# A two-layer MoE trunk on one core: block ends without GpSimd's drain, first gathers and first weight splits moved into the routing stage

## The chip, the cores and the metric

The program runs on one NeuronCore of a Trainium2 chip. Its engines work side by side and meet through semaphores only: TensorE (PE, and PEld for its weight loads), VectorE (DVE), ScalarE (ACT), GpSimd (POOL) and SyncE (SP), which here only issues DMAs. The metric is the device time of one execution in microseconds, lower is better.

## The reference, cut to what matters

1024 tokens of width 1024 pass through an attention mixer, a mixture of experts (MoE), a state-space mixer and a second MoE. The change touches the MoE, which runs twice (layer 0 and layer 1):

```python
def hierarchical_moe(h, w_group, b_group, w_router, b_router, w_gate, w_up, w_down):
    # top-1 group of 4, top-2 experts of the 8 in it; 32 experts, D = 1024, D_EXPERT = 512
    g_prob = softmax(t @ w_group + b_group)
    e_val, e_idx = top_k(in_group_logits, 2)
    ...
    # every expert's tokens are padded to blocks of 128 rows; row_tok says which token a row holds
    def expert_block(args):
        toks, gts, e = args
        xb = t[toks]
        hid = silu(xb @ w_gate[e]) * (xb @ w_up[e])
        return (hid @ w_down[e]) * gts
    y_rows = lax.map(expert_block, ...)
    y = zeros.at[row_tok].add(y_rows)
```

All of it is float32. The kernel keeps the precision by splitting each operand into a high and a low part and adding three products (`split_product`, lines 174 to 176).

## The kernel before

The kernel is a row of stages. Each is one `Block`: a program per engine, then an end at which all engines wait for each other (line 155 in the profile: every engine drains, then POOL collects their signals and releases them). Most stages then free the semaphores of earlier ones on POOL (line 150), which no other engine waits for. There are twelve such block ends.

A MoE layer is two stages in a row. `plan_stage` (from line 2108) normalizes the tokens, stores them to `HN` in DRAM, computes the router's logits and then, on DVE in one long chain of small steps (each waits for the one before), picks the experts and works out which token goes to which row: `M.tokens` (line 2384), `M.rows` (2386) and the list of experts `M.plan`. PE helps with small matmuls (L2224, L2228, L2233). SP meanwhile loads the first six pieces of expert weights, 1 MB each, into `moes_raw` (line 2918). ACT's last work in this stage are two exponentials (L2260). POOL only clears three buffers at its start.

`expert_stage` (from line 2387) takes the experts in rounds of two blocks of 128 rows. A block's weights are six pieces of 128x2048: two of gate, two of up, two of down, twelve pieces a round. For every piece ACT writes the high part `w_high` (`high`, L2602), DVE the low part `w_low` = raw minus high (`low`, L2673), PE multiplies (L174 to L176), and SP loads the next piece into a raw buffer as soon as `w_low` frees it (L2438, six raw buffers; the split parts have four). Before the rounds the stage has a head: POOL gathers the tokens of the first two blocks into `xg` with two indirect DMAs (L2480), PE turns each (L2585) into `py`, ACT and DVE split what is turned (L2660, L2733), and PE does ten transposes that nobody reads (L182) to stay warm. ACT and DVE put the first three pieces between these steps: piece 0, x of block 0, piece 1, x of block 1, piece 2. In the rounds POOL gathers the next tokens (L2462 to L2465) and scatters the results to `Y` (L2471 to L2475). At the end SP waits for the last scatter, issues the loads of the first rows of `Y` (L2455, `y_in`) and goes to the block's end. What follows is `ssd_project_stage` after layer 0 and `combine_stage` after layer 1; both begin by adding `Y` to `X` (L1544, L2784).

The lines that set this order in the head are, on ACT, DVE and POOL:

```python
            high(0, 0)
            for a in range(2):
                act.wait_ge(x_turned, 2 * (a + 1) + PRIMED)
                nc.scalar.activation(xh[a][:, :, :], turned_first(a), ACT.Copy).then_inc(x_high, 2)
                high(0, 1 + a)
...
            for a in range(2):
                nc.gpsimd.indirect_dma_start(out=xg[a][:, :], out_offset=None, in_=K.HN[:, :], ...
```

Of the kernel before, what the change touches and what calls it, by code (L numbers as in the profile page):

```python
# [18 lines left out]
F32R = mybir.dt.float32r  # L19
ALU = mybir.AluOpType  # L20
ACT = mybir.ActivationFunctionType
AX = mybir.AxisListType

P = 128
# [34 lines left out]
RAW_SLOTS, SPLIT_SLOTS = 6, 4  # L59
# [65 lines left out]
class Stage:  # L125
# [21 lines left out]
    def block(self, clear=True):  # L147

        if clear and Stage.spent:
            self.nc.clear_and_free_semaphores(Stage.spent)  # L150
            Stage.spent = []
        return self.ctx.enter_context(self.nc.Block())
# [11 lines left out]
def bits(x):  # L164

    return x.bitcast(F32)
# [1941 lines left out]
def plan_stage(nc, K, A, layer, M, first_weights):  # L2108
# [6 lines left out]
    with Stage(nc, f"plan{layer}") as st:  # L2115
# [30 lines left out]
        wr_loaded, fold_ok, lt_clear, mean, root, rstd_ok = (st.sem(n) for n in (  # L2146
            "wr_loaded", "fold_ready", "logits_cleared", "mean", "root", "rstd_ok"))
# [22 lines left out]
        @block.gpsimd  # L2170
        def _(pool):
            nc.gpsimd.memset(lt[P // 4:P // 2, :], 0.0).then_inc(lt_clear, 1)  # L2172
            pool.wait_ge(lt_clear, 1)
            for a in range(2):
                nc.gpsimd.memset(M.xg[a][:, :], 0.0).then_inc(cleared, 1)
            pool.wait_ge(cleared, 2)

# [59 lines left out]
        def _(act):  # L2237
# [22 lines left out]
            nc.scalar.activation(ex[:, :], ex[:, :], ACT.Exp).then_inc(expd, 1)  # L2260

        @block.vector
        def _(dve):
# [95 lines left out]
            for h in range(2):  # L2359
# [25 lines left out]
                                   op1=ALU.add)  # L2385
            step(V.tensor_scalar(M.rows[:, :], ptab, float(NO_ROW), None, ALU.add))
def expert_stage(nc, K, A, layer, M):
# [7 lines left out]
    with Stage(nc, f"moe{layer}") as st:  # L2395
        wh, wl = ([st.sb(f"{n}{j}", [P, PIECE], F32R) for j in range(SPLIT_SLOTS)] for n in ("w_high", "w_low"))
# [16 lines left out]
        cleared, owners, planned = (st.sem(n) for n in ("cleared", "owners", "planned"))  # L2413
# [44 lines left out]
        def _(pool):  # L2458
# [10 lines left out]
            def scatter(i, a):  # L2469
                pool.wait_ge(stored[a], i * 16 + 16)  # L2470
                nc.gpsimd.tensor_copy(back[a][:, :], M.rows[:, bass.ds(i * 2 + a, 1)]).then_inc(ready[a], 1)  # L2471
                pool.wait_ge(ready[a], i + 1 + PRIMED)
                pool.wait_ge(y_kept, i * 2 + a + 1 + PRIMED)
                nc.gpsimd.tensor_tensor(spare[:, 2 + a:3 + a], back[a][:, :], back[a][:, :], ALU.add)
                nc.gpsimd.indirect_dma_start(out=Y[:, :], out_offset=bass.IndirectOffsetOnAxis(ap=back[a][:, :], axis=0),  # L2475
                                             in_=y[a][:, :], in_offset=None, bounds_check=2 * S - 1, oob_is_err=False).then_inc(stored[a], 16)


            for a in range(2):
                nc.gpsimd.indirect_dma_start(out=xg[a][:, :], out_offset=None, in_=K.HN[:, :],  # L2480
                                             in_offset=bass.IndirectOffsetOnAxis(ap=M.tokens[:, a:a + 1], axis=0),
                                             bounds_check=S - 1, oob_is_err=False).then_inc(gathered[a], 16)
# [16 lines left out]
            for a in range(2):  # L2499
                scatter(n, a)  # L2500
                pool.wait_ge(gathered[a], n * 16 + 32)
            pool.nop()
# [92 lines left out]
        def _(act):  # L2595
# [61 lines left out]
            high(0, 0)  # L2657
            for a in range(2):
                act.wait_ge(x_turned, 2 * (a + 1) + PRIMED)
                nc.scalar.activation(xh[a][:, :, :], turned_first(a), ACT.Copy).then_inc(x_high, 2)  # L2660
                high(0, 1 + a)
# [5 lines left out]
        def _(dve):  # L2667
# [62 lines left out]
            low(0, 0)  # L2730
            for a in range(2):
                dve.wait_ge(x_high, 2 * (a + 1) + PRIMED)
                nc.vector.tensor_tensor(xl[a][:, :, :], turned_first(a), bits(xh[a][:, :, :]), ALU.subtract).then_inc(x_low, 2)  # L2733
                low(0, 1 + a)
# [157 lines left out]
def moe_layer(nc, K, A, layer):  # L2892
    M = Names()
    with Stage(nc, f"moes{layer}") as st:
        M.raw = [st.sb(f"raw{j}", [P, PIECE]) for j in range(RAW_SLOTS)]
        M.raw_loaded = [st.sem(f"raw_loaded{j}") for j in range(RAW_SLOTS)]
        M.plan, M.upto = st.sb("plan", [P, 1 + NBLK], I32), st.sb("upto", [P, NE])
# [127 lines left out]
```

## Time and profile before

| what | value |
|---|---|
| device time, median of 3 runs | 2784.25 us (2784.13 to 2786.8) |
| span of the profiled execution, first to last instruction | 2785.1 us |
| TensorE busy | 2641.9 us, 95% of the span |
| VectorE, ScalarE, GpSimd busy | 67%, 58%, 19% |
| mean granted TensorE clock | 0.973 of 2.4 GHz |
| plan stage, layer 0 and layer 1 | 617.66 to 660.93, 2109.94 to 2153.57 us |
| expert stage, layer 0 and layer 1 | 660.93 to 1254.38, 2153.57 to 2748.20 us |

The stages' ends are the times at which the barrier of line 155 lets ScalarE go. The profile was taken on one execution, and the page gives no time for it other than its span, which lies 0.85 us above the median and inside the range of the runs. TensorE is the busy engine nearly everywhere; what is of interest are the short stretches in which it stands still, at the heads of the stages.

### The profile page before, as it was taken

To read this page: it belongs to the slowest core of one execution; us is meant where nothing else is said; L and a number is where in the kernel's file an instruction comes from. 1 tells how busy PE (TensorE), PEld (TensorE's weight loads), DVE (VectorE), ACT (ScalarE), POOL (GpSimd) and SP (SyncE) were. 2 spreads that over 40 slices of the span, in tenths; PEclk is the share of its full clock that TensorE was granted. 3 is DMA by queue.
4 is the path that set the end of the run, shared out by engine and by line. 5 is a ranking of instruction groups with operands and counts; after the bars stand their busy time and mean duration, and the time that the engine had idled before them with its cause. 6 is when DMAs were issued, how large, how long until landed. Compare 5 with 4: busy or idle time off the path is not lost. (4 is left out here: it accounts for less than half of the span.)

```text
span 2785.1 us, 40185 instructions
## 1 busy us (share of the span) xinstructions
PE 2641.9 (95%) x13841; PEld 2134.9 (77%) x13841; DVE 1865.7 (67%) x2201; ACT 1609.6 (58%) x2036; POOL 542.5 (19%) x464
## 2 busy tenths in 40 slices
PE   8999999897999999987999999998998999999993
PEld 7887667675888888876788887877885788888882
DVE  6326666536888888876572542785335788888896
ACT  4225555424888888865331232883212888888883
POOL 0000000001344444420000000441000333444440
PEclk9999999998999999998999999999999999999997
DMA  4315110026999999966242324883114899999996
GB/s 155 97 50 182 40 47 24 31 76 235 371 381 378 387 388 384 382 257 205 72 123 69 121 88 139 311 295 136 46 38 158 327 392 380 374 379 380 380 374 240
DMA packets 238390, 619.22 MB, mean 222 GB/s; under 512 B 31977, under 2 KB 76545, under 8 KB 238145
## 3 DMA queue, kind: packets, MB, share of 16 engines
q1 hardware_dynamic: 206992, 558.88, 55.4%
q0 software_dynamic: 19136, 33.61, 3.2%
q10 hardware_dynamic: 12144, 25.17, 2.5%
q8 instruction: 74, 1.21, 0.2%
q14 instruction: 44, 0.35, 0.0%
HBM read 567.08 MB, written 86.13 MB: 235 GB/s over the span
## 5 line engine op out<-in xcount | busy, mean ns | idle before, releaser
L2673 DVE TENSOR_TENSOR moe_w_low<-moes_raw,moe_w_high 128x2048 fp32r<-128x2048 f32 x384 | 865.0, 2286 | 131.8 <-ACT moe_w_high L2602 131.7
L2602 ACT ACTIVATE moe_w_high<-moes_raw 128x2048 fp32r<-128x2048 f32 x384 | 721.5, 1914 | 49.9 <-PEq L155 36.1
L2462 POOL COPY moe_pick<-moes_tokens 128x1 int32 (+1 forms) x64 | 103.1, 1612 | 594.5 <-PE moe_px L2515 585.1
L174 PE MATMUL moe_py<-moe_w_high,moe_h_high 128*128 128x512 f32 x512 | 209.4, 409 | 0.0
L174 PE MATMUL moe_pg<-moe_w_high,moe_x_high 128*128 128x512 f32 x512 | 204.7, 400 | 0.0
L174 PE MATMUL moe_pu<-moe_w_high,moe_x_high 128*128 128x512 f32 x512 | 204.4, 399 | 0.0
L176 PE MATMUL moe_py<-moe_w_high,moe_h_low 128*128 128x512 f32 x512 | 201.1, 393 | 0.0
L176 PE MATMUL moe_pg<-moe_w_high,moe_x_low 128*128 128x512 f32 x512 | 201.1, 393 | 0.0
L176 PE MATMUL moe_pu<-moe_w_high,moe_x_low 128*128 128x512 f32 x512 | 200.8, 392 | 0.0
L175 PE MATMUL moe_py<-moe_w_low,moe_h_high 128*128 128x512 f32 x512 | 199.5, 390 | 0.0
L175 PE MATMUL moe_pg<-moe_w_low,moe_x_high 128*128 128x512 f32 x512 | 199.2, 389 | 0.0
L175 PE MATMUL moe_pu<-moe_w_low,moe_x_high 128*128 128x512 f32 x512 | 199.0, 389 | 0.0
L2172 POOL MEMSET plan_lt<- 32x1024 f32 x2 | 1.9, 943 | 824.4 <-POOLq L155 824.4
L935 ACT ACTIVATE att_pr<-att_pr,att_nmx 128x256 f32<-128x256 f32 (+7 forms) x128 | 99.2, 775 | 109.1 <-DVE att_nmx L892 108.2
L174 PE MATMUL sproj_pm<-ssd_high,sproj_w_high 128*128 128x512 f32 x384 | 149.9, 390 | 0.0
L176 PE MATMUL sproj_pm<-ssd_high,sproj_w_low 128*128 128x512 f32 x384 | 149.5, 389 | 0.0
L175 PE MATMUL sproj_pm<-ssd_low,sproj_w_high 128*128 128x512 f32 x384 | 149.4, 389 | 0.0
L1358 ACT ACTIVATE pre<-sproj_pm 128x512 f32<-128x512 f32 x48 | 28.7, 598 | 165.0 <-PE sproj_pm L176 165.0
L2475 POOL DMA_INDIRECT Y<-moe_y,moe_back x64 | 115.4, 1803 | 22.5 <-issue 22.5
L176 PEld LDWEIGHTS moe_pg<-moe_w_high,moe_x_low 128*128 128x128 f32 x512 | 96.2, 188 | 22.5
L176 PEld LDWEIGHTS moe_pu<-moe_w_high,moe_x_low 128*128 128x128 f32 x512 | 96.1, 188 | 22.5
L176 PEld LDWEIGHTS moe_py<-moe_w_high,moe_h_low 128*128 128x128 f32 x512 | 96.1, 188 | 22.4
(442 smaller groups left out, 6110.6 us busy)
## 6 DMA issues: line engine op xcount, KB each, us to landing
moes_raw<-in_w_gate SPq DMA_DIRECT2D x128, 1024.0 KB, 7.5
moes_raw<-in_w_up SPq DMA_DIRECT2D x128, 1024.0 KB, 7.7
moes_raw<-in_w_down SPq DMA_DIRECT2D x128, 1024.0 KB, 8.2
XC<-pre SPq DMA_DIRECT2D x24, 512.0 KB, 5.1
Z<-sproj_z SPq DMA_DIRECT2D x32, 256.0 KB, 2.3
scan_z<-Z SPq DMA_DIRECT2D x32, 256.0 KB, 5.6
YS<-scan_y ACTq DMA_DIRECT2D x32, 256.0 KB, 5.7
y_first<-YS SPq DMA_DIRECT2D x16, 512.0 KB, 3.8
```

The lines of the kernel that those rows point to most:

```text
L174: nc.tensor.matmul(out, lh, rh, start=start, stop=False)
L175: nc.tensor.matmul(out, lh, rl, start=False, stop=False)
L176: return nc.tensor.matmul(out, ll, rh, start=False, stop=stop)
L935: nc.scalar.activation(pr[r][:, 0:w], pr[r][:, 0:w], ACT.Exp, bias=nmx[:, r:r + 1], scale=-1.0, accum_out=den[:, r:r + 1]).then_inc(exped, 1)
L1358: nc.scalar.activation(u[i % 2][:, LEFT + h * HALF:LEFT + (h + 1) * HALF], pm[v % BANKS][:, :], ACT.Copy).then_inc(evicted, 1)
L2172: nc.gpsimd.memset(lt[P // 4:P // 2, :], 0.0).then_inc(lt_clear, 1)
L2462: nc.gpsimd.tensor_copy(pick[a][:, :], M.tokens[:, bass.ds(b, 1)]).then_inc(picked[a], 1)
L2475: nc.gpsimd.indirect_dma_start(out=Y[:, :], out_offset=bass.IndirectOffsetOnAxis(ap=back[a][:, :], axis=0), in_=y[a][:, :], in_offset=None ...
L2602: nc.scalar.activation(wh[c % SPLIT_SLOTS][:, :], M.raw[j][:, :], ACT.Copy).then_inc(w_high, 1)
L2673: nc.vector.tensor_tensor(wl[j][:, :], M.raw[c % RAW_SLOTS][:, :], bits(wh[j][:, :]), ALU.subtract).then_inc(w_low, 1)
```

## The change

It has four parts.

1. Every block ends with `no_gpsimd_drain=True`: POOL no longer drains before it collects the signals. In the expert stage POOL waits for its two last scatters and its own last steps by semaphore instead (`stored`, `touched`).
2. The two first gathers move from the head of the expert stage to POOL's end of the plan stage, where POOL waits for `M.tokens` (a new semaphore `tokens_ready`) and for the stores to `HN`.
3. The high parts of the first three pieces (`FIRST = 3`) move to ACT's end of the plan stage, and their low parts move from DVE to POOL, in the plan stage ahead of the gathers. The buffers for them are allocated outside both stages.
4. In the head of the expert stage ACT and DVE lose these three pieces.

```diff
-        return self.ctx.enter_context(self.nc.Block())
+        return self.ctx.enter_context(self.nc.Block(no_gpsimd_drain=True))
...
             pool.wait_ge(cleared, 2)
+            for c in range(FIRST):
+                pool.wait_ge(M.w_high, c + 1 + PRIMED)
+                nc.gpsimd.tensor_tensor(M.wl[c][:, :], M.raw[c][:, :], bits(M.wh[c][:, :]), ALU.subtract).then_inc(M.w_low, 1)
+            pool.wait_ge(M.w_low, FIRST + PRIMED)
+            for a in range(RING):
+                pool.wait_ge(stored[a], 16 * (NT // RING))
+            pool.wait_ge(tokens_ok, 1)
+            for a in range(2):
+                nc.gpsimd.indirect_dma_start(out=M.xg[a][:, :], out_offset=None, in_=K.HN[:, :],
+                                             in_offset=bass.IndirectOffsetOnAxis(ap=M.tokens[:, a:a + 1], axis=0),
+                                             bounds_check=S - 1, oob_is_err=False).then_inc(M.gathered[a], 16)
...
             nc.scalar.activation(ex[:, :], ex[:, :], ACT.Exp).then_inc(expd, 1)
+            for c in range(FIRST):
+                act.wait_ge(M.raw_loaded[c], 16)
+                nc.scalar.activation(M.wh[c][:, :], M.raw[c][:, :], ACT.Copy).then_inc(M.w_high, 1)
...
-                                   op1=ALU.add)
+                                   op1=ALU.add).then_inc(tokens_ok, 1)
...
-        wh, wl = ([st.sb(f"{n}{j}", [P, PIECE], F32R) for j in range(SPLIT_SLOTS)] for n in ("w_high", "w_low"))
+        wh, wl = (x + [st.sb(f"{n}{j}", [P, PIECE], F32R) for j in range(FIRST, SPLIT_SLOTS)] for n, x in (("w_high", M.wh), ("w_low", M.wl)))
...
-                nc.gpsimd.tensor_tensor(spare[:, 2 + a:3 + a], back[a][:, :], back[a][:, :], ALU.add)
+                nc.gpsimd.tensor_tensor(spare[:, 2 + a:3 + a], back[a][:, :], back[a][:, :], ALU.add).then_inc(touched, 1)
...
-            for a in range(2):
-                nc.gpsimd.indirect_dma_start(out=xg[a][:, :], out_offset=None, in_=K.HN[:, :],
-                                             in_offset=bass.IndirectOffsetOnAxis(ap=M.tokens[:, a:a + 1], axis=0),
-                                             bounds_check=S - 1, oob_is_err=False).then_inc(gathered[a], 16)
...
                 pool.wait_ge(gathered[a], n * 16 + 32)
+            for a in range(2):
+                pool.wait_ge(stored[a], n * 16 + 32)
+            pool.wait_ge(touched, n * 2 + 2)
             pool.nop()
...
-            high(0, 0)
             for a in range(2):
                 act.wait_ge(x_turned, 2 * (a + 1) + PRIMED)
                 nc.scalar.activation(xh[a][:, :, :], turned_first(a), ACT.Copy).then_inc(x_high, 2)
-                high(0, 1 + a)
...
-            low(0, 0)
             for a in range(2):
                 dve.wait_ge(x_high, 2 * (a + 1) + PRIMED)
                 nc.vector.tensor_tensor(xl[a][:, :, :], turned_first(a), bits(xh[a][:, :, :]), ALU.subtract).then_inc(x_low, 2)
-                low(0, 1 + a)
```

POOL from the plan stage's start into the expert stage, before (the row of L155 is the plan block's end):

```order
L2172 MEMSET plan_lt 32x1024
L2175 MEMSET moes_xg 128x1024 x2
L155 UNCONDITIONAL_BRANCH
L2457 UNCONDITIONAL_BRANCH
L2417 TENSOR_LOAD moes_plan
L2417 ISA x2
L2480 DMA moes_xg<-HN,moes_tokens 128x1024 x2
L2483 MEMSET moe_unused 128x4
```

The same place on POOL in the changed kernel:

```order
L2172 MEMSET plan_lt 32x1024
L2175 MEMSET moes_xg 128x1024 x2
L2179 ISA
L2179 TENSOR_TENSOR moes_w_low<-moes_raw,moes_w_high 128x2048 x3
L2185 DMA moes_xg<-HN,moes_tokens 128x1024 x2
L155 UNCONDITIONAL_BRANCH
```

The two gathers have moved ahead of the block's end, and three subtractions of 128x2048 stand before them in the same queue.

DVE from the last steps of the plan into the expert stage's head, before:

```order
L2384 SCALAR_TENSOR_TENSOR moes_tokens<-plan_lg,plan_second 128x48
L2386 TENSOR_SCALAR moes_rows<-plan_lg 128x48
L155 UNCONDITIONAL_BRANCH
...
L2729 CAST moes_plan<-moe_sg 128x16
L2673 TENSOR_TENSOR moe_w_low<-moes_raw,moe_w_high 128x2048
L2733 TENSOR_TENSOR moe_x_low<-moe_py,moe_x_high 128x1024
L2673 TENSOR_TENSOR moe_w_low<-moes_raw,moe_w_high 128x2048
L2733 TENSOR_TENSOR moe_x_low<-moe_py,moe_x_high 128x1024
L2673 TENSOR_TENSOR moe_w_low<-moes_raw,moe_w_high 128x2048
```

The same place on DVE in the changed kernel:

```order
L2398 SCALAR_TENSOR_TENSOR moes_tokens<-plan_lg,plan_second 128x48
L2400 TENSOR_SCALAR moes_rows<-plan_lg 128x48
L155 UNCONDITIONAL_BRANCH
...
L2739 CAST moes_plan<-moe_sg 128x16
L2742 TENSOR_TENSOR moe_x_low<-moe_py,moe_x_high 128x1024 x2
```

The three subtractions of weight pieces are gone from DVE's head, and the two splits of the tokens follow each other. ACT's head loses its three copies of 128x2048 (L2602) in the same way; they stand behind the second exponential of the plan.

## Rows read from the trace of the kernel before

**Rows 1.** Windows view, expert stage 0: busy us of PE, PEld, DVE, ACT, POOL; clock, DMA.

```profile
676.00:1245.00 569.00, 569.00 (x2676) 469.33 (x2675) 498.36 (x315) 485.11 (x376) 222.71 (x185) 1.00 0.97 369
```

**Rows 2.** Timeline, PE, head of expert stage 0: start, us, instruction, idle before and releaser.

```profile
667.13 1.97 PE L2585 MATMUL moe_py<-consts,moes_xg 128*128 128x128 f32 x8 [7.34 <-DMA moes_xg<-HN,moes_tokens]
673.02 1.97 PE L2585 MATMUL moe_py<-consts,moes_xg 128*128 128x128 f32 x8 [3.93 <-DMA moes_xg<-HN,moes_tokens]
...
676.39 0.48 PE L174 MATMUL moe_pg<-moe_w_high,moe_x_high 128*128 128x512 f32 x1
```

**Rows 3.** The same, head of expert stage 1.

```profile
2165.90 1.97 PE L2585 MATMUL moe_py<-consts,moes_xg 128*128 128x128 f32 x8 [4.77 <-DMA moes_xg<-HN,moes_tokens]
...
2169.65 0.77 PE L174 MATMUL moe_pg<-moe_w_high,moe_x_high 128*128 128x512 f32 x1
```

**Rows 4.** Timeline, DVE: the step that writes the tokens in plan 0.

```profile
660.16 0.21 DVE L2384 SCALAR_TENSOR_TENSOR moes_tokens<-plan_lg,plan_second 128x48 int32<-128x48 f32 x1
```

**Rows 5.** Timeline, DVE: the tokens of plan 1.

```profile
2152.81 0.21 DVE L2384 SCALAR_TENSOR_TENSOR moes_tokens<-plan_lg,plan_second 128x48 int32<-128x48 f32 x1
```

**Rows 6.** Timeline, POOL: the two first gathers of layer 0.

```profile
662.64 1.16 POOL L2480 DMA_INDIRECT moes_xg<-HN,moes_tokens  x1 [41.63 <-issue]
664.11 2.94 POOL L2480 DMA_INDIRECT moes_xg<-HN,moes_tokens  x1 [0.30 <-issue]
```

**Rows 7.** View of line L2480, window 660 to 668: landing of these two gathers.

```profile
DMA to landing us min/median/max: 4.4/6.7/8.9
```

**Rows 8.** Timeline, ACT: its last work in plan 0, its first in expert stage 0.

```profile
643.73 0.21 ACT L2260 ACTIVATE plan_ex<-plan_ex 128x8 f32<-128x8 f32 x1 [4.38 <-DVE plan_ex L2324]
661.82 1.91 ACT L2602 ACTIVATE moe_w_high<-moes_raw 128x2048 fp32r<-128x2048 f32 x1 [17.89 <-PEq L155]
```

**Rows 9.** Timeline, SP: it issues the first two pieces in plan 0.

```profile
628.12 2.22 SPq L2918 DMA_DIRECT2D moes_raw<-in_w_gate  x2
```

**Rows 10.** View of line L1896, POOL in the scan: duration ns min/median/max.

```profile
L1896 POOL TENSOR_TENSOR scan_y<-scan_yi,scan_z x32: 1260/1275/2197, 1746.4 to 1902.8; 128x512 f32<-128x512 f32 x32
```

**Rows 11.** View of line L1902, another POOL operation of the scan, likewise.

```profile
L1902 POOL TENSOR_TENSOR scan_state<-scan_state,heads x24: 1042/1042/1044, 1745.4 to 1893.7; 128x512 f32<-128x512 f32 x24
```

**Rows 12.** Timeline, all engines, in the scan: DVE and POOL side by side.

```profile
1775.26 1.22 DVE L1842 TENSOR_TENSOR scan_W<-scan_dec,scan_cbm 128x1024 f32<-128x1024 f32 x1
...
1775.42 2.19 POOL L1896 TENSOR_TENSOR scan_y<-scan_yi,scan_z 128x512 f32<-128x512 f32 x1 [0.93 <-DVE scan_yi L1862]
```

**Rows 13.** Timeline, POOL in expert stage 0, two operations on one column.

```profile
710.46 2.15 POOL L2471 COPY moe_back<-moes_rows 128x1 int32 x1
712.70 2.13 POOL L2474 TENSOR_TENSOR moe_spare<-moe_back 128x1 int32<-128x1 int32 x1
```

**Rows 14.** Timeline, DVE at the same time.

```profile
710.28 4.49 DVE L2673 TENSOR_TENSOR moe_w_low<-moes_raw,moe_w_high 128x2048 fp32r<-128x2048 f32 x2 [1.09 <-ACT moe_w_high L2602]
```

**Rows 15.** Timeline, DVE in plan 0, steps that read two SBUF tensors, first to last.

```profile
646.24 0.19 DVE L2337 CUSTOM_DVE_ANT_0 plan_diag<-plan_more,consts 128x32 f32<-128x32 f32 x1
...
648.98 0.88 DVE L2348 TENSOR_TENSOR plan_prod<-plan_choice,plan_cum 128x256 f32<-128x256 f32 x2
...
658.18 0.17 DVE L2373 TENSOR_TENSOR weight<-weight,plan_ex 128x8 f32<-128x8 f32 x1
```

**Rows 16.** View of line L155 (block end) around the end of expert stage 0: durations in ns.

```profile
L155 POOLq DRAIN  x1: 6692/6692/6692, 1247.5 to 1247.5; - x1
...
L155 SPq DRAIN  x1: 123/123/123, 1251.7 to 1251.7; - x1
```

**Rows 17.** Timeline behind that block end.

```profile
1254.46 0.39 SPq L1213 DMA_DIRECT2D gain<-in_w_in_ssd  x1
...
1258.63 1.33 ACT L1339 ACTIVATE sproj_gate_high<-gain,vecs 128x512 fp32r<-128x512 f32 x2 [2.68 <-DMA gain<-in_w_in_ssd]
```

**Rows 18.** Timeline behind the end of expert stage 1.

```profile
2749.17 2.69 DVE L2784 SCALAR_TENSOR_TENSOR X<-consts,weight,X 128x1024 f32<-128x1024 f32 x2 [15.79 <-DMA consts<-Y]
```

**Rows 19.** View of line L155 over the whole run: POOL's drains, durations in ns.

```profile
L155 POOLq DRAIN  x12: 34/40/6692, 0.7 to 2749.2; - x12
```

More of the change, by code:

```diff
@@ L58 @@
 PIECE = D * DE // P // 2
-RAW_SLOTS, SPLIT_SLOTS = 6, 4
+RAW_SLOTS, SPLIT_SLOTS, FIRST = 6, 4, 3
 KIND_OF = ('gate', 'gate', 'up', 'up') * 2 + ('down',) * 4
@@ L2145, in plan_stage @@
         ptab, pfirst = lg[0][:, 0:NBLK], lg[1][:, 0:NE]
-        wr_loaded, fold_ok, lt_clear, mean, root, rstd_ok = (st.sem(n) for n in (
-            "wr_loaded", "fold_ready", "logits_cleared", "mean", "root", "rstd_ok"))
+        wr_loaded, fold_ok, lt_clear, mean, root, rstd_ok, tokens_ok = (st.sem(n) for n in (
+            "wr_loaded", "fold_ready", "logits_cleared", "mean", "root", "rstd_ok", "tokens_ready"))
         rows, turned, kept, by_expert, lt_ok, logits = (st.sem(n) for n in (
@@ L2412, in expert_stage @@
         picked, ready = M.picked, M.ready
-        cleared, owners, planned = (st.sem(n) for n in ("cleared", "owners", "planned"))
+        cleared, owners, planned, touched = (st.sem(n) for n in ("cleared", "owners", "planned", "touched"))
         block = st.block(clear=False)
@@ L2896, in moe_layer @@
         M.raw_loaded = [st.sem(f"raw_loaded{j}") for j in range(RAW_SLOTS)]
+        M.wh, M.wl = ([st.sb(f"{n}{j}", [P, PIECE], F32R) for j in range(FIRST)] for n in ("w_high", "w_low"))
         M.plan, M.upto = st.sb("plan", [P, 1 + NBLK], I32), st.sb("upto", [P, NE])
```

## The prediction

> **What bounds the kernel now.** First the windows view of an expert stage: TensorE is busy for all of 569.00 us at the full granted clock, while VectorE has 498.36 and ScalarE 485.11 [rows 1]. The two expert stages are 1188 of 2785 us and are TensorE's, so nothing inside them moves the time; what moves it is when TensorE's unbroken run begins, and what comes between two stages. So read the timeline at the head. In layer 0 TensorE turns block 0's tokens at 667.13, waits 3.93 us for the second gather, turns block 1 at 673.02, and starts the first expert product at 676.39, 3.37 us later [rows 2]. From 2165.90 to 2169.65 it is 3.75 us in layer 1 [rows 3]. Both waits are for gathers. What they depend on are the tokens, which VectorE's chain finishes at 660.16 + 0.21 = 660.37 and 2152.81 + 0.21 = 2153.02 [rows 4, 5]. From tokens to first product it is 16.0 us in layer 0 and 16.6 in layer 1. That the tokens come out of one chain on VectorE, with every other engine waiting, is the second thing to see: a microsecond added to this chain is a microsecond of the kernel.
>
> **The gathers moved.** Before, the first gather starts at 662.64, 2.27 us after the tokens (block end, reading the plan), the second at 664.11 and takes 2.94 instead of 1.16 [rows 6]; they land 4.4 and 8.9 us after their start [rows 7]. Issued straight behind the tokens, the first starts some 0.6 us after them (0.30 us of issuing stands between the two gathers, the rest for the semaphore), lands at +0.6 + 4.4 = +5.0, and is turned by +7.0 (1.97 us, rows of L2585). The second starts 1.5 us after the first, and if it is as quick lands at +6.5, before its turn. The first product follows 3.4 us after the start of that turn, at +10.4 in layer 0 and, with 3.75, at +10.8 in layer 1. So 16.0 - 10.4 = 5.6 and 16.6 - 10.8 = 5.8 us are saved, **11.4 us** together, if the tokens are as early as now. If the second gather still needed 8.9 us, it would land at +11.0 and the saving would be 1.6 in layer 0; I take the quick one, since part of the 8.9 is the 2.94 us of its own issue beside a VectorE subtraction that is gone from there.
>
> **The first three pieces.** In VectorE's and ScalarE's heads these six operations cost nothing once x is what is last. On ScalarE the copies fall into 17.89 us without work, which begin at 643.73 + 0.21 = 643.94 [rows 8]; the pieces were asked for from 628.12 [rows 9]. At 1.91 us each the high parts are there at 645.9, 647.8 and 649.7: free of charge. Pieces 3 and later are split in the head as the head frees up; 569 us over 2676 products is 0.21 us each [rows 1], so twelve products per piece are 2.6 us and three ready pieces cover 7.7, while piece 3 takes 1.91 us on ScalarE and 2.28 on VectorE. Free too.
>
> **GpSimd's three subtractions.** GpSimd's operation on two tensors of 128x512 takes 1.26 us at least [rows 10], another kind 1.04 [rows 11]. Four times as many columns give 4.2 to 5.0; with a fixed part that isn't repeated I take 4.5, so 13.5 us in a row from 645.9, to 659.4. That would be 1 us ahead of the tokens, and the whole would be free, if nobody disturbed anybody. The trace says that they do. The scan's GpSimd operation of 1.26 us takes 2.19 when it starts at 1775.42, within VectorE's L1842 (1775.26 to 1776.48), which reads two SBUF tensors: it ends 1.13 us after VectorE's, as if it had begun there [rows 12]. In the expert stage a copy of one column on GpSimd that begins at 710.46 ends at 712.61, when VectorE's subtraction ends, although VectorE goes on at once with the next; the one after it waits again, to 714.83 [rows 13, 14]. So the two engines take turns, one whole operation at a time, and whoever waits is served next. No row shows VectorE waiting for a long GpSimd operation: none of its two-tensor operations begins within one. That cost lies between nothing and the full 13.5 us. I take it as the turns make it, the nearest reading of these rows.
>
> In the plan VectorE's steps that read two SBUF tensors run from L2337 at 646.24 to L2373 at 658.18, seventeen of them, 7.1 us in all; between 646.24 and L2348 at 648.98 the steps read PSUM and need no turn [rows 15]. GpSimd takes its first turn at 645.9 and holds it to 650.4: VectorE stands from 646.24, **4.2 us**. GpSimd's second turn runs from 650.6 to 655.1; VectorE gets through its PSUM steps and stands at 653.15, **1.9 us**. It does the first half of L2348, GpSimd takes the third turn, VectorE stands for all of it, **4.5 us**. Tokens come 10.6 us later, in either layer: **+21.2 us**. With 4.2 us an operation it is 9.7, with 5.0 it is 12.1.
>
> The Trainium skill speaks against this part of the change. "SBUF — State Buffer", section "Who interferes with whom", says that a VectorE instruction with two SBUF inputs and a GpSimd instruction that reads SBUF exclude each other for a whole instruction, and that the order of issue decides who blocks. The rows agree for GpSimd's side (2.19 us instead of 1.26); no row here shows the other. By the rule the sum is the one above, without it the rival "no stall" below.
>
> **The drains.** At the end of expert stage 0 GpSimd's drain takes 6692 ns from 1247.5, to 1254.2, while SP, the next latest, is through at 1251.7 + 0.12 [rows 16]. Without it the release comes at about 1252.0, 2.3 us sooner. What is late next is the weight load issued at 1254.46, for which ScalarE waits until 1258.63 [rows 17]. It moves up by 2.3, but queues behind 1 MB of `Y` rows that is under way; **-1.8 us** (bounds 0 and -2.4). At the end of expert stage 1 VectorE waits until 2749.17 not for the release but for the rows of `Y` [rows 18], whose load SP issues before its own drain, and from there it is busy: **0**. Of the twelve drains the median is 40 ns [rows 19]; the other ten are worth nothing.
>
> **Sum.** The profiled span is 2785.1, the median 2784.25, so differences are put on the median: -11.4 + 21.2 - 1.8 = +8.0, **2792.3 us**, rounded to 2792. With 4.2 and 5.0 us per subtraction it is 2790.5 and 2795.3.
>
> **Rivals.**
> - *No stall: the kernel is faster.* VectorE goes on while a GpSimd operation is under way, and GpSimd loses little. The tokens stay at 660.4: -11.4 - 1.8, **2771**. For it: no row shows VectorE stalled, and GpSimd has a slack of 1 us. Against it: GpSimd is held for VectorE's whole operation, and a door that one side holds so is odd if the other doesn't. It decides if VectorE's chain has no gap behind 646.2.
> - *GpSimd gives way: no change.* VectorE is never held, GpSimd's three operations stretch by VectorE's 7.1 us, from 645.9 to 666.5. As they stand ahead of the gathers in GpSimd's queue, these start 6.1 us late although the tokens are there: 2 x 6.1 - 11.4 - 1.8 = -1.0, **2783**. For it: the rows show only GpSimd waiting. Against: it would have to be interrupted within an operation.
> - *GpSimd keeps its turn for all three.* If its next operation begins before VectorE is let in (the pieces are ready by 649.7), VectorE stands from 646.24 to 659.4, 13.2 us: 26.4 - 11.4 - 1.8 = +13.2, **2797.5**. For it: the operations are back to back in one queue. Against: the copy of rows 13 gave way after one.
> - *The move of the gathers brings less*, since the second one stays slow beside the weight loads: up to 4 us more per layer on any of these.
>
> **How the numbers follow.** Turns 0.42, all three kept 0.22, no stall 0.22, gives way 0.14. The forecast is the first. No stall alone is more than 2 in 10, so the range reaches down to it, and up to the case in which all three are kept: 2770 to 2799. The forecast's own range is 2788 to 2796. A difference of 0.2% (5.6 us) is about what a measurement of this kernel can tell from none. Slower by more: most of the first case and all of the second, 0.60. Same: the last case, and the low end of the first, 0.18. Faster: 0.22.
>
> **What would show it.** Steps of VectorE between 646 and 656 with gaps or durations of 2 to 4.5 us beside `moes_w_low` on GpSimd, three of them per layer; L2398 at about 671 instead of 660. If the steps have their old 0.17 to 1.2 us and GpSimd's operations take 4.5, it is "no stall"; if GpSimd's take 6 or more, it "gives way". The first product should stand 10.4 us behind the tokens, and the release of expert stage 0 4.4 us after GpSimd's last scatter begins, not 6.8. I am wrong if VectorE's chain isn't touched, or if a GpSimd operation of 128x2048 is far from 4.5 us.

## The result, and the profile after

The changed kernel takes 2795.97 us (median of 8 runs, 2787.71 to 2800.35) against 2784.27 (8 runs, 2783.59 to 2786.8). The ratio is 1.0031 with a 95% interval of 1.0021 to 1.0040: slower by 8.6 us, between 5.8 and 11.1. That is the ratio times the time before; the two medians lie 11.7 apart, and the runs of the changed kernel spread by 12.6. The profiled execution took 2791.88 us, its span is 2790.0. The forecast was 2792.

**The plan's chain.** The timeline of VectorE in plan 0 of the changed kernel (start, us, instruction; the plan begins 0.5 us earlier than in the kernel before, and L2301, L2351 and L2362 are the steps that were L2287, L2337 and L2348):

```profile
645.12 0.18 DVE L2300 TENSOR_SCALAR plan_more<-plan_more 128x32 f32<-128x32 f32 x1
645.34 4.42 DVE L2301 TENSOR_SCALAR plan_more<-plan_more 128x32 f32<-128x32 f32 x1
649.80 4.43 DVE L2351 CUSTOM_DVE_ANT_0 plan_diag<-plan_more,consts 128x32 f32<-128x32 f32 x1
...
654.31 1.52 DVE L2355 TENSOR_TENSOR plan_before<-plan_before,plan_pcum 128x32 f32<-128x32 f32 x7
655.86 0.42 DVE L2356 TENSOR_TENSOR plan_cum<-plan_before,plan_pcum 128x256 f32<-128x256 f32 x1
656.32 0.42 DVE L2359 SCALAR_TENSOR_TENSOR plan_cum<-plan_lg,plan_cum 128x256 f32<-128x256 f32 x1
656.78 2.15 DVE L2362 TENSOR_TENSOR plan_prod<-plan_choice,plan_cum 128x256 f32<-128x256 f32 x1
...
669.69 0.21 DVE L2398 SCALAR_TENSOR_TENSOR moes_tokens<-plan_lg,plan_second 128x48 int32<-128x48 f32 x1
```

The timelines of ScalarE and GpSimd beside it, and the view of line L2179 (durations in ns, min/median/max, both layers):

```profile
643.16 5.49 ACT L2274 ACTIVATE moes_w_high<-moes_raw 128x2048 fp32r<-128x2048 f32 x3
645.20 13.44 POOL L2179 TENSOR_TENSOR moes_w_low<-moes_raw,moes_w_high 128x2048 fp32r<-128x2048 f32 x3 [24.70 <-ACT moes_w_high L2274]
```

```profile
L2179 POOL TENSOR_TENSOR moes_w_low<-moes_raw,moes_w_high x6: 4483/4500/4517, 645.2 to 2147.0; 128x2048 fp32r<-128x2048 f32 x6
```

GpSimd's three subtractions run without a gap from 645.20 to 658.64. Three VectorE steps that last 0.18, 0.19 and 0.44 us elsewhere last until one of the three subtractions is over: L2301 to 649.76, L2351 to 654.23, the first half of L2362 to 658.93. Their excess is 4.24 + 4.24 + 1.71 = **10.2 us**. The steps between (L2355, L2356, L2359) run beside the third subtraction at their old lengths. They read PSUM (`plan_pcum`, `plan_lg`) and one SBUF tensor. Plan 1 has the same: 4.42 and 4.43 us, and 2.61 instead of 0.88 for the two halves of L2362. (L2300, of the same form as L2301, starts 0.08 us before the first subtraction and isn't held.) The tokens are ready at 669.90 and 2163.19: 52.7 and 53.2 us behind the plan's start, where it was 42.7 and 43.1.

**The gathers and the head.** GpSimd's two gathers of layer 0, the view of their line (time to landing), and TensorE's timeline in both heads, to be held against [rows 2, 3, 6, 7]:

```profile
670.88 1.18 POOL L2185 DMA_INDIRECT moes_xg<-HN,moes_tokens  x1 [12.24 <-DVE moes_tokens L2398]
672.36 0.99 POOL L2185 DMA_INDIRECT moes_xg<-HN,moes_tokens  x1 [0.30 <-issue]
```

```profile
DMA to landing us min/median/max: 4.5/4.6/4.8
```

```profile
675.39 3.76 PE L2597 MATMUL moe_py<-consts,moes_xg 128*128 128x128 f32 x16 [6.43 <-DMA moes_xg<-HN,moes_tokens]
678.94 1.50 PE L182 MATMUL moe_ph<-consts 128*128 128x128 f32 x10
680.21 0.49 PE L174 MATMUL moe_pg<-moes_w_high,moe_x_high 128*128 128x512 f32 x1
...
2168.34 1.97 PE L2597 MATMUL moe_py<-consts,moes_xg 128*128 128x128 f32 x8 [5.71 <-DMA moes_xg<-HN,moes_tokens]
2171.07 1.97 PE L2597 MATMUL moe_py<-consts,moes_xg 128*128 128x128 f32 x8 [0.76 <-DMA moes_xg<-HN,moes_tokens]
...
2174.65 0.48 PE L174 MATMUL moe_pg<-moes_w_high,moe_x_high 128*128 128x512 f32 x1
```

The second gather lands 4.8 us after its start instead of 8.9. The two blocks are turned in one go in layer 0 (sixteen products without the 3.93 us between them). From the tokens to the first product it is 680.21 - 669.90 = 10.3 us, before 16.0; in layer 1 it is 2174.65 - 2163.19 = 11.5, before 16.6: **10.9 us** saved in all.

**The expert stage** in the windows view (PE, PEld, DVE, ACT, POOL busy, clock, DMA) is as it was [rows 1]:

```profile
680.00:1249.00 569.00, 569.00 (x2676) 469.47 (x2674) 496.25 (x314) 483.48 (x375) 222.16 (x186) 1.00 0.97 370
```

**The end of expert stage 0**, timeline, to be held against [rows 16, 17]. The view of the block end's line has no row of GpSimd's drain any more.

```profile
1251.34 1.00 POOL L2489 DMA_INDIRECT Y<-moe_y,moe_back  x1 [0.51 <-issue]
1254.63 0.82 SPq L2469 DMA_DIRECT2D consts<-Y  x2
1255.93 0.39 SPq L1213 DMA_DIRECT2D gain<-in_w_in_ssd  x1
...
1258.14 1.28 DVE L1544 SCALAR_TENSOR_TENSOR X<-consts,weight,X 128x1024 f32<-128x1024 f32 x1 [14.80 <-DMA consts<-Y]
...
1261.98 1.33 ACT L1339 ACTIVATE sproj_gate_high<-gain,vecs 128x512 fp32r<-128x512 f32 x2 [4.55 <-DMA gain<-in_w_in_ssd]
```

Counted from the start of GpSimd's last scatter, the weight load is issued at +4.6 (before: 1254.46 - 1247.56 = +6.9). It lands at +10.6 (before: 1258.63 - 1247.56 = +11.1). Of 2.3 us, 0.4 is left.

Together: +20.4 for the plans, -10.9 for the gathers, -0.4 here, +0.5 at the end of expert stage 1 (span's end 46.06 us behind the last product, before 45.53) make +9.6. The runs say +8.6. The spans of the two profiled executions lie only 4.9 apart, since stretches that these terms leave out happened to be shorter in the changed kernel's trace: 2.9 us in the scan, 0.6 in the products of layer 1, 0.5 ahead of the first plan. The sum is therefore made of distances within a stage.

### The profile page after: what moved, and what is told of

Read it like the earlier page. It is cut to its first block and busy times, and to the rows that moved or that the text cites. A ratio compares the mean times of both kernels' runs of the same rounds, so it can differ in the third digit from the quotient of the medians.

```text
span 2790.0 us, 40233 instructions
## 1 busy us (share of the span) xinstructions
PE 2640.1 (95%) x13841; PEld 2130.9 (76%) x13841; DVE 1872.4 (67%) x2195; ACT 1609.3 (58%) x2036; POOL 563.4 (20%) x470
## 3 DMA queue, kind: packets, MB, share of 16 engines
q1 hardware_dynamic: 206992, 558.88, 55.2%
## 5 line engine op out<-in xcount | busy, mean ns | idle before, releaser
L2683 DVE TENSOR_TENSOR moes_w_low<-moes_raw,moes_w_high 128x2048 fp32r<-128x2048 f32 x282 | 637.3, 2288 | 74.3 <-ACT moes_w_high L2614 74.2
L2614 ACT ACTIVATE moes_w_high<-moes_raw 128x2048 fp32r<-128x2048 f32 x282 | 529.5, 1915 | 10.9 <-PE moe_pg L176 10.3
L2683 DVE TENSOR_TENSOR moe_w_low<-moes_raw,moe_w_high 128x2048 fp32r<-128x2048 f32 x96 | 219.7, 2289 | 59.6 <-ACT moe_w_high L2614 59.6
L174 PE MATMUL moe_pg<-moes_w_high,moe_x_high 128*128 128x512 f32 x512 | 204.4, 399 | 0.0
L176 PE MATMUL moe_pg<-moes_w_high,moe_x_low 128*128 128x512 f32 x512 | 200.8, 392 | 0.0
L175 PE MATMUL moe_pg<-moes_w_low,moe_x_high 128*128 128x512 f32 x512 | 199.0, 389 | 0.0
L2614 ACT ACTIVATE moe_w_high<-moes_raw 128x2048 fp32r<-128x2048 f32 x96 | 183.8, 1914 | 3.5 <-PE moe_pu L176 3.1
L174 PE MATMUL moe_py<-moes_w_high,moe_h_high 128*128 128x512 f32 x384 | 158.8, 414 | 0.0
L176 PE MATMUL moe_py<-moes_w_high,moe_h_low 128*128 128x512 f32 x384 | 150.9, 393 | 0.0
L175 PE MATMUL moe_py<-moes_w_low,moe_h_high 128*128 128x512 f32 x384 | 149.9, 390 | 0.0
L892 DVE CUSTOM_DVE_ANT_0 att_pr<-att_sc,consts 128x256 f32<-128x256 f32 (+7 forms) x128 | 96.1, 751 | 16.9 <-PE att_sc L826 12.3
```

What stands on the lines that cost most here:

```text
L174: nc.tensor.matmul(out, lh, rh, start=start, stop=False)
L175: nc.tensor.matmul(out, lh, rl, start=False, stop=False)
L176: return nc.tensor.matmul(out, ll, rh, start=False, stop=stop)
L892: nc.vector.tensor_tensor_reduce(pr[n % RING][:, 0:w], sc[a][:, 0:w], m[:, S - w:S], 1.0, -NEG, ALU.add, ALU.min, nmx[:, n % RING:n % RING ...
L2614: nc.scalar.activation(wh[c % SPLIT_SLOTS][:, :], M.raw[j][:, :], ACT.Copy).then_inc(w_high, 1)
L2683: nc.vector.tensor_tensor(wl[j][:, :], M.raw[c % RAW_SLOTS][:, :], bits(wh[j][:, :]), ALU.subtract).then_inc(w_low, 1)
```

## The experiments

The experiments ran in two groups on two chips, and each group has its own runs of the kernel before: median 2786.13 (2782.39 to 2790.4) for the drain alone, VectorE's low parts, the memsets and the changed kernel again, 2785.82 (2780.93 to 2790.16) for the other four. Ratios are against these. A difference between kernels of different groups crosses chips; it is marked below.

### The drain alone

The kernel before without the drain, and with the waits that take its place:

```diff
-        return self.ctx.enter_context(self.nc.Block())
+        return self.ctx.enter_context(self.nc.Block(no_gpsimd_drain=True))
...
+            for a in range(2):
+                pool.wait_ge(stored[a], n * 16 + 32)
+            pool.wait_ge(touched, n * 2 + 2)
```

> The kernel before with only the block ends changed (no GpSimd drain; GpSimd waits for its scatters instead). My sum: the release at the end of expert stage 0 comes 2.3 us sooner behind the last scatter, of which the next stage keeps 1.8 us by the prediction, and by the profile of the changed kernel only about 0.4 (there the first weight load landed 2.4 us behind the second load of Y rows, 3.1 before); nothing at the end of expert stage 1. So 2782.5 by the prediction, 2783.9 by that profile. Rival: the drain's whole 2.3 us count at both ends: 2779.7.

Measured: 2786.04 us, ratio 0.9998 (0.9989 to 1.0007), that is between -3.1 and +2.0 us. That leaves room for the two smaller gains expected (0.4 and 1.8) and for none, and rules out the largest (4.6); the trace is finer. Its timeline at the end of expert stage 0:

```profile
1248.46 1.00 POOL L2475 DMA_INDIRECT Y<-moe_y,moe_back  x1 [0.51 <-issue]
1251.75 0.82 SPq L2455 DMA_DIRECT2D consts<-Y  x2
1253.05 0.39 SPq L1213 DMA_DIRECT2D gain<-in_w_in_ssd  x1
...
1255.30 1.28 DVE L1544 SCALAR_TENSOR_TENSOR X<-consts,weight,X 128x1024 f32<-128x1024 f32 x1 [14.85 <-DMA consts<-Y]
...
1258.85 1.33 ACT L1339 ACTIVATE sproj_gate_high<-gain,vecs 128x512 fp32r<-128x512 f32 x2 [4.29 <-DMA gain<-in_w_in_ssd]
...
1265.24 1.12 PE L1293 MATMUL sproj_tp<-consts,sproj_hn 128*128 128x128 f32 x4 [18.63 <-ACT sproj_hn L1381]
```

VectorE now waits for the `Y` rows themselves (issued 1251.75, used 1255.30). Before, the first of them had landed by the time the drain released it. The weight load is issued 2.3 us earlier (+4.6 behind the scatter) and lands 0.7 earlier (+10.4). TensorE stands still for 18.63 us where it was 19.25 in the kernel before: -0.6. At the end of expert stage 1 the way to the end of the span grew from 45.53 to 46.15: +0.6, which is not explained. The drain's removal by itself is worth nothing that these runs can tell.

### The same, with VectorE doing the low parts in the head

The changed kernel without GpSimd's subtractions in the plan:

```diff
-            for c in range(FIRST):
-                pool.wait_ge(M.w_high, c + 1 + PRIMED)
-                nc.gpsimd.tensor_tensor(M.wl[c][:, :], M.raw[c][:, :], bits(M.wh[c][:, :]), ALU.subtract).then_inc(M.w_low, 1)
-            pool.wait_ge(M.w_low, FIRST + PRIMED)
...
+            low(0, 0)
+            low(0, 1)
...
+            low(0, 2)
```

> The changed kernel, but the low parts of the first three pieces stay on VectorE in the expert stage's head (pieces 0 and 1 before the tokens' splits, piece 2 behind them); GpSimd only gathers. Turns theory: nothing holds VectorE's chain, the tokens are at 660 as before, the first product 10.4 us behind them in layer 0 and 10.8 to 11.5 in layer 1 instead of 16.0 and 16.6, so -11 us for the heads and -0.4 to -0.7 for the drains: 2772.5. Rival, the lateness comes from something else that was added to the plan (the three copies on ScalarE, the waits for HN): tokens at 670 still and a time of 2792 to 2796.

Measured: **2777.12 us** (2775.98 to 2779.29), ratio 0.9963 (0.9949 to 0.9977): 10.3 us faster than the kernel before, between 6.4 and 14.2. Tokens 43.5 and 43.1 us behind the plan's start, first product 10.4 and 11.5 us behind the tokens. Against the changed kernel in the same group it is 20.0 us, and two times the 10.2 us of held steps are 20.4. So the rival expectation falls: ScalarE's copies and the waits for `HN`, which stayed in the plan, are not what made the tokens late. The expected 2772.5 us was missed by 4.6: the kernel before is 1.9 slower in this group, and of the 11.7 us expected 10.3 came (by the ratio).

### Memsets in place of the subtractions

```diff
-                nc.gpsimd.tensor_tensor(M.wl[c][:, :], M.raw[c][:, :], bits(M.wh[c][:, :]), ALU.subtract).then_inc(M.w_low, 1)
+                nc.gpsimd.memset(bits(M.wl[c][:, :]), 0.0).then_inc(M.w_low, 1)
```

> The changed kernel with GpSimd's three subtractions replaced by three memsets of the same 128x2048 buffers: the low parts of three pieces are left out. It writes and reads nothing. If what excludes VectorE is GpSimd's reading, VectorE's steps that read two SBUF tensors (L2351, L2362) keep their old 0.19 and 0.44 us and the tokens come at 660, time near 2773. If any GpSimd operation holds VectorE, three steps are stretched by the length of a memset (0.95 us per 1024 columns, so 1.9 each) and the tokens come about 5 us late.

This kernel leaves out the low parts of three pieces. Measured: one run, 2782.63 us. The view of GpSimd's line, and VectorE's timeline in plan 1:

```profile
L2179 POOL MEMSET moes_w_low<- x6: 1805/1828/1841, 642.6 to 2139.3; 128x2048 f32 x6
```

```profile
2135.68 1.89 DVE L2300 TENSOR_SCALAR plan_more<-plan_more 128x32 f32<-128x32 f32 x1
2137.61 1.74 DVE L2301 TENSOR_SCALAR plan_more<-plan_more 128x32 f32<-128x32 f32 x1
2139.38 0.19 DVE L2351 CUSTOM_DVE_ANT_0 plan_diag<-plan_more,consts 128x32 f32<-128x32 f32 x1
```

The memset starts at 2135.73 and is followed by two more. L2351, with two SBUF inputs, runs at its usual 0.19 us beside the third. But L2300 and L2301, with one input of 128x32, each last as long as a memset: 3.3 us in each layer. So a GpSimd operation that only writes holds these one-input steps, and not the two-input one. Neither of the two expectations was met: the two-input step kept its time, as the first had it, but the total is 9.6 us above its 2773, because L2300 and L2301 were held, which neither named. Two times 3.3 us on the 2777.12 of the experiment before are 2783.7. In both layers the trace has L2300 start 0.05 us before the memset, and it is held all the same; which of the two asked first, a difference so small doesn't show.

### Copies in place of the subtractions

```diff
-                nc.gpsimd.tensor_tensor(M.wl[c][:, :], M.raw[c][:, :], bits(M.wh[c][:, :]), ALU.subtract).then_inc(M.w_low, 1)
+                nc.gpsimd.tensor_copy(M.wl[c][:, :], M.raw[c][:, :]).then_inc(M.w_low, 1)
```

> The changed kernel with GpSimd's three subtractions in the plan replaced by copies of the raw piece (one input from SBUF, same 128x2048 size). The low parts of the first three pieces are therefore not computed. With subtractions the plan's VectorE step L2301 (one input) took 4.42 us and L2351 (two inputs) 4.43 us; with memsets, which read nothing, L2300 and L2301 took 1.89 and 1.74 us and L2351 its usual 0.19. Theory 1: whatever GpSimd instruction reads SBUF holds a two-input VectorE instruction for its whole length, so L2351 (and L2362, if a copy still runs) is held by a copy as by a subtraction; a copy should last between the memset's 1.8 and the subtraction's 4.5 us, so L2301 and L2351 each show about one such length and the tokens come 3 to 9 us later than without GpSimd work. Theory 2: a two-input VectorE instruction is held only by a two-input GpSimd instruction; then L2351 stays at 0.19 us and only the one-input steps L2300 and L2301 are stretched, as beside memsets, and the tokens come one or two copies later.

This kernel too leaves out the low parts of three pieces. Measured: one run, 2784.02 us. The same two views:

```profile
L2179 POOL CAST moes_w_low<-moes_raw x6: 1892/1892/1895, 645.3 to 2141.1; 128x2048 fp32r<-128x2048 f32 x6
```

```profile
2137.62 1.78 DVE L2301 TENSOR_SCALAR plan_more<-plan_more 128x32 f32<-128x32 f32 x1
2139.44 1.81 DVE L2351 CUSTOM_DVE_ANT_0 plan_diag<-plan_more,consts 128x32 f32<-128x32 f32 x1
...
2141.33 1.52 DVE L2355 TENSOR_TENSOR plan_before<-plan_before,plan_pcum 128x32 f32<-128x32 f32 x7
```

The two-input L2351 is held again, for the length of one copy. That is theory 1: it is enough that GpSimd reads SBUF. And the hold has the length of GpSimd's operation, 1.8 us beside copies of 1.89 and 4.4 beside subtractions of 4.50. The tokens come 3.6 and 3.0 us later than in the kernel before, the low end of the 3 to 9 expected, since no copy still ran when L2362 came. Beside copies and memsets the only two-input step is therefore L2351, a custom instruction; that an ordinary TENSOR_TENSOR behaves like it is shown for the subtraction alone (L2362).

### One piece instead of three

```diff
-RAW_SLOTS, SPLIT_SLOTS, FIRST = 6, 4, 3
+RAW_SLOTS, SPLIT_SLOTS, FIRST = 6, 4, 1
```

(with pieces 1 and 2 split in the head, as in the kernel before)

> The changed kernel with one weight piece instead of three split in the plan; the other two are split in the expert stage's head as before. Theory (each GpSimd subtraction beside the plan's SBUF-only VectorE steps costs one hold): one hold of 4.2 us in each layer at L2301, L2351 at 0.19 and L2362 at 0.88 us; the tokens of each layer 4.2 us later than in the kernel whose low parts are all on VectorE, the first product again 10.4 and 11.5 us behind the tokens; total 2777.1 + 8.5 = 2785.6 us (the three pieces cost 10.2 a layer). Rival (the cost doesn't come from GpSimd's subtractions but from other work moved into the plan): 2777 or 2796 us.

Measured: 2784.89 us (2779.55 to 2787.82, 12 runs), ratio 0.9993 (0.9984 to 1.0001). VectorE in plan 1:

```profile
2138.56 4.39 DVE L2301 TENSOR_SCALAR plan_more<-plan_more 128x32 f32<-128x32 f32 x1
2142.99 0.19 DVE L2351 CUSTOM_DVE_ANT_0 plan_diag<-plan_more,consts 128x32 f32<-128x32 f32 x1
```

One hold of 4.2 us a layer, as expected. The total is 7.8 us above the kernel without GpSimd's subtractions (expected 8.5) and 12.3 below the changed kernel, both across chips. First products stand 10.2 and 11.8 us behind the tokens (expected 10.4 and 11.5). The tokens are 3.6 and 5.3 us later than there instead of 4.2 each; in plan 1 the chain started its `plan_more` steps 0.9 us later, with a granted clock of 0.89 in the plan's first 29 us.

### The gathers alone

The kernel before with the gathers in the plan and no drain, and no piece split ahead:

```diff
+            for a in range(RING):
+                pool.wait_ge(stored[a], 16 * (NT // RING))
+            pool.wait_ge(tokens_ok, 1)
+            for a in range(2):
+                nc.gpsimd.indirect_dma_start(out=M.xg[a][:, :], out_offset=None, in_=K.HN[:, :],
...
-            for a in range(2):
-                nc.gpsimd.indirect_dma_start(out=xg[a][:, :], out_offset=None, in_=K.HN[:, :],
```

> The kernel before with only the gathers moved into the plan and the drain off: no weight piece is split in the plan, neither by ScalarE nor by GpSimd. Theory (the gain is the gathers' alone, the early high parts are nearly worthless): tokens as before (42.7 to 43.1 us behind the plan's start), first product 11 to 12 us behind them, since ScalarE now makes a high part of 1.9 us between the two x_high; total within 1 to 3 us above the 2777.1 us of the kernel with ScalarE's copies in the plan: 2778 to 2780. Rival (the pieces split early carry part of the gain): the first product 13 to 16 us behind the tokens, 2783 us or more.

Measured: **2776.84 us** (2775.56 to 2779.68), ratio 0.9966 (0.9953 to 0.9979), the fastest kernel of the study, not to be told from the 2777.12 above (across chips), and the simpler of the two. Expected were 2778 to 2780; the rival (2783 or more) falls. TensorE in the head of layer 1:

```profile
2155.21 1.97 PE L2596 MATMUL moe_py<-consts,moes_xg 128*128 128x128 f32 x8 [5.69 <-DMA moes_xg<-HN,moes_tokens]
2157.89 1.97 PE L2596 MATMUL moe_py<-consts,moes_xg 128*128 128x128 f32 x8 [0.70 <-DMA moes_xg<-HN,moes_tokens]
...
2161.64 0.78 PE L174 MATMUL moe_pg<-moe_w_high,moe_x_high 128*128 128x512 f32 x1
```

The first product stands 10.1 and 11.6 us behind the tokens (expected 11 to 12), the tokens 42.7 and 44.9 us behind the plan's start (42.7 to 43.1). The run of products is 570.8 us long in layer 0 instead of 569.3, so 1.5 us is lost behind its start, and the first product's 0.3 us of lead doesn't make that good; in the total nothing of it is seen. Splitting pieces ahead, by whichever engine, is worth nothing that these runs can tell.

The same trace answers what had slowed the second gather before. In the head of layer 0 two gathers follow each other while a weight load, issued at 665.36 and landed 5.5 us later, is on its way. The one at 667.19 takes 1.09 us. The other starts within VectorE's subtraction of a weight piece, with its two SBUF inputs, and takes 2.91:

```profile
667.19 1.09 POOL L2478 DMA_INDIRECT moes_xg<-HN,moe_pick  x1 [0.55 <-issue]
...
668.98 2.29 DVE L2684 TENSOR_TENSOR moe_w_low<-moes_raw,moe_w_high 128x2048 fp32r<-128x2048 f32 x1 [0.51 <-ACT moe_w_high L2613]
...
669.29 2.91 POOL L2478 DMA_INDIRECT moes_xg<-HN,moe_pick  x1 [0.52 <-issue]
```

In the kernel before the second gather (664.11, 2.94 us) stood in the same way within VectorE's subtraction:

```profile
663.89 2.28 DVE L2673 TENSOR_TENSOR moe_w_low<-moes_raw,moe_w_high 128x2048 fp32r<-128x2048 f32 x1
```

Each of these two slow gathers ends 0.9 us after the subtraction does. So the slow issue goes with VectorE's subtraction; a weight load on its way doesn't bring it about by itself.

### The drain kept in the changed kernel

```diff
-        return self.ctx.enter_context(self.nc.Block(no_gpsimd_drain=True))
+        return self.ctx.enter_context(self.nc.Block())
```

> The changed kernel with GpSimd's drain at block ends back in, nothing else. Theory: a drain waits until indirect transfers that GpSimd issued have landed; at the plan's end these are the two gathers, which land 7.2 and 7.8 us behind the tokens, so the block ends some 8 us behind the tokens instead of 0.5 to 1.4, and the turns of the gathered rows, which began 5.2 to 5.5 us behind the tokens, begin at 9 or later: 3 to 4 us later in each layer, total 2797 + 7 = 2804 us. Rival (a drain is worth nothing anywhere, as in the kernel before, where taking it out alone moved 0.1 us): 2797 us and the turns at 5.2 to 5.5.

Measured: 2803.56 us (2803.16 to 2804.2), ratio 1.0064 (1.0050 to 1.0079); 6.4 us above the 2797.15 us of the changed kernel (next experiment; across chips; by the two ratios it is 7.5). View of the block end's line, from 668 to 680 and from 1250 to 1265, and TensorE's timeline in the head of layer 0:

```profile
L155 POOLq DRAIN  x1: 6480/6480/6480, 670.3 to 670.3; - x1
...
L155 POOLq DRAIN  x2: 52/2754/5455, 1257.5 to 1264.0; - x2
```

```profile
678.01 3.67 PE L2597 MATMUL moe_py<-consts,moes_xg 128*128 128x128 f32 x16 [9.87 <-PEq L155]
...
682.80 0.48 PE L174 MATMUL moe_pg<-moes_w_high,moe_x_high 128*128 128x512 f32 x1
```

The turns begin 8.95 and 8.3 us behind the tokens instead of 5.5 and 5.2, the first product 13.7 and 13.8 behind them instead of 10.3 and 11.5. So the drain that is worth nothing in the kernel before costs 3.4 and 2.3 us at the heads once the gathers stand in front of it. The edit does one thing more. It leaves the expert stage's waits for the last scatters in place and puts the drain behind them, where the kernel before has the drain alone: it starts 3.6 us after the last scatter's start, not beside it. TensorE then stands still for 21.22 us at the end of expert stage 0 (changed kernel: 18.86), and from the last product to the end of the span it is 48.15 us (46.06): 2.4 and 2.1 us more, which the expectation left out. By the trace the four places add up to 10.2 us, more than the 6.4 to 7.5 of the runs; the expected 2804 us was met in part by luck. The reason given there, that the drain waits for landings, holds less well too: at the end of the expert stage the waits had already seen every scatter landed at 1257.3, and the drain still took 5.46 us.

### The changed kernel again

> The changed kernel once more, for the spread of its times (2787.7 to 2800.4 in eight runs, 2783.6 to 2786.8 before) and for a second profile. If the spread comes from the stretch in which VectorE and GpSimd take turns, the tokens' time behind the stage's start differs between the two profiles by several us. If it comes from TensorE's clock, the tokens are at the same place to 0.1 us and a stretch of TensorE's products is longer at a lower granted clock. By my sum the median should be 2792; measured was 2796.

Measured: 2797.15 us (2792.59 to 2800.45), ratio 1.0037 (1.0024 to 1.0051). It is slower here as well. The profiled span is 2795.0 with tokens 55.2 and 53.2 us behind the plan's start, the first of them 2.5 us later than in the first trace. That isn't the hold: the held steps last 4.41 and 4.43 us as before, and 2.0 of the 2.5 us are there before the first of them begins. The plan's first 30 us have a granted clock of 0.88 there and of 0.94 in the first trace. The scan, which the change doesn't touch, takes 173.2 us in the first trace of the changed kernel (clock 0.97), 176.3 in this one (0.95) and 179.3 in the one with memsets (0.95):

```profile
1734.50:1907.70 173.20, 163.37 (x1104) 132.83 (x1104) 134.34 (x212) 135.59 (x385) 75.20 (x60) 0.97 0.82 277
...
1735.70:1912.00 176.30, 166.47 (x1104) 136.07 (x1104) 134.31 (x212) 135.72 (x386) 75.29 (x60) 0.95 0.80 272
...
1727.40:1906.70 179.30, 168.00 (x1104) 136.65 (x1104) 134.73 (x212) 135.81 (x385) 75.26 (x60) 0.95 0.80 267
```

The two traces of the changed kernel are 5.0 us apart, and the scan (3.1) and the first plan (2.5) are where. What set the clock in either stretch, no run here shows. Such stretches are the reason that single terms are read here from distances within a stage, not from spans.

## Why the prediction was right

- **The total.** +8.0 forecast, +8.6 (5.8 to 11.1) measured by the ratio; the median of 2795.97 lies at the upper edge of the forecast's own range of 2788 to 2796. The two large terms, +21.2 and -11.4, came out as +20.4 and -10.9. That the first is what makes the kernel slower isn't luck: without GpSimd's subtractions 20.0 us came back, and with one of the three kept 7.8 us of these were lost again. The wide range of 2770 to 2799 held the times of all three named rivals too (2771, 2783, 2797.5), so that a time within it says little; what was met is the sign, the size of the two terms and the held steps in the trace.
- **The gathers.** First product at +10.4 and +10.8 forecast, +10.3 and +11.5 measured, so 5.7 and 5.2 us where 5.6 and 5.8 were forecast. The parts were less well sized: the first gather starts 1.0 us behind the tokens, not 0.6, the second lands at +7.2, not +6.5. The turns make up for it in layer 0. In layer 1 the second gather took 5.6 us to land and they don't.
- **The second gather** is quick without VectorE's subtraction beside it: 0.99 us of issue in layer 0 and 1.45 in layer 1 instead of 2.94 and 2.99. The last rival falls.
- **A subtraction of 128x2048** takes 4.50 us, forecast 4.5 from a quarter of its size. The copies on ScalarE were free (643.16 to 648.65, within its idle time).
- **The holds.** That a two-input VectorE step stands for GpSimd's whole operation is shown by experiment: L2351 is held beside a subtraction and beside a copy, each time for that operation's length, and not held beside a memset. The rule in the Trainium skill, "SBUF — State Buffer", section "Who interferes with whom", says the same, and the traces of the changed kernel (4.43 us), of the copies (1.81) and of the memsets (0.19) agree.
- **Where the holds fell, the step was wrong.** The prediction counted only the steps with two SBUF inputs, and put 4.2 us on L2337, 1.9 at 653.15 and 4.5 between the halves of L2348. But L2301, a step with one input, was held first. So L2351 (formerly L2337) met the second subtraction, and L2362 only the rest of the third, since 2.4 us of PSUM steps ran beside that: 4.24 + 4.24 + 1.71 instead of 4.2 + 1.9 + 4.5. The sums are 10.2 and 10.6 because both ways VectorE stands for nearly all of 13.4 us but the PSUM steps. The same section of the Trainium skill lists `tensor_scalar` among the operations that can take a mode with both ports and then contend; the prediction passed over that sentence. With it L2287 would have been counted as the first step that can be held.
- **The drain** was the term that failed: -1.8 forecast, -0.4 measured in the changed kernel, -0.6 in the experiment, and +0.5 to +0.6 at the other end that was put at 0. The release did come at +4.5, as forecast (4.4). What was mis-sized is what is late next: the weight load moved up by 2.3 us but took 6.0 us instead of 4.2. The `Y` load stood 1.3 us ahead of it instead of 3.6; in the experiment on the drain alone it is 5.8 us with 1.3, and with the drain kept 3.8 us with 6.0. The closer the two loads, the longer the second takes, as the prediction had it, but by more than it allowed. The lower bound of 0 was the better value.
- **The rivals.** "No stall" (2771) and "GpSimd gives way" (2783) fall with the first fence: the steps are held, and GpSimd's operations keep their 4.50 us. "GpSimd keeps its turn for all three" is nearer than its chance of 0.22 says: the three start back to back, and VectorE gets in just one step at each seam. Its price of 13.2 us left out the PSUM steps.

Not explained: why the drain takes 5.5 to 6.7 us at the end of blocks in which GpSimd issued indirect transfers and 34 to 52 ns at the other block ends (but for 1.4 us at the end of the scan, beside GpSimd's own last operation of 1.26). No run here separates the number of transfers, their age and their kind.

## What to carry to other kernels

Work moved to an idle engine is free only if it doesn't hold up the engine that is on the path. For GpSimd's work beside a chain on VectorE, ask which steps of the chain read two SBUF tensors, or are one-input TENSOR_SCALAR steps from SBUF to SBUF (both kinds were held here), and move the work beside steps that read PSUM, or leave it where it was. When a change is a bundle, price each part on its own: here a part worth some -10 us was bundled with one worth +20, and the bundle without it is the better kernel (2776.84 us). And a transfer issued earlier needn't land as much earlier: of 2.3 us 0.4 was left.

## What the runs showed of the hardware

- A VectorE step of 128x32 that lasts 0.18 us lasts 4.4 beside a GpSimd subtraction of 128x2048 (4.50 us), 1.8 beside a copy (1.89) and 1.7 to 1.9 beside a memset (1.83), if it has one SBUF input and is a TENSOR_SCALAR. The custom step L2351, with two SBUF inputs and 0.19 us alone, is held by the first two (4.43 and 1.81 us) and not by the memset. Steps with one PSUM and one SBUF input are held by none of them: seven of 128x32 take 1.52 us beside the third subtraction, the third copy and the third memset, and 1.51 with nothing beside them.
- The issue of an indirect gather takes 1.0 to 1.2 us on GpSimd, and 2.9 to 3.0 if it starts within a VectorE subtraction of 128x2048 from SBUF; it then ends 0.9 us after the subtraction.
- On GpSimd a subtraction costs 2.4 times a copy of the same size (4.50 and 1.89 us).
- GpSimd's drain behind indirect transfers takes 6.1 to 6.7 us, and 5.46 us even where all of them have landed; its other drains take 34 to 52 ns, and 1.4 us beside its own last operation in the scan.
